# Compressed keys and values and the gates of a sparse attention layer: weights and tokens as the 256 and 512 wide moving operands of TensorE

## The edit

The eight w1 tiles join the plan: they are loaded ahead like any other weight tile and are split into halves. The streams are stored split as well, as high and low halves, ordered by place in the stride, row of 16 tokens and group, so that the 128 columns of one pair of places are contiguous; they become the stationary operand, and 256 columns of w1 move. Each stream's result has blocks and groups on the partitions, is copied to SBUF and turned by two transposes. The position embedding is written into the columns of the unused 32nd block, so its bias comes out as a column of the same product; w1 tiles of the later half run first, since the earlier half needs that column overwritten. Splitting the w1 tiles is interleaved with the chunks of the x3b normalisation. For the gates the 48 weight columns become stationary and the 512 tokens move; the sigmoid is taken on 48 x 512, and four transposes, put behind the first query tile, give the rows.

```diff
-        for name in ("a_w_in", "a_w_out", "w_kvc", "w_kvs", "w_vsw", "w_gates", "b_q", "b_z", "b_w_out"):
+        for name in ("a_w_in", "a_w_out", "w_kvc", "w_kvs", "w_vsw", "cmp_w1", "w_gates", "b_q", "b_z", "b_w_out"):
...
-        strm = [view(GROUPS * 528, GROUPS, 528) for _ in range(2)]
+        strm_at = pos[0]
+
+        strm = [[view(CMP_STRIDE // 2 * CMP_ROWS * GROUPS, CMP_STRIDE // 2, CMP_ROWS, GROUPS, mem=arena_r)
+                 for _ in range(2)] for _ in range(2)]
+        strm_all = arena_r[:, strm_at:pos[0]].bitcast(F32).rearrange("p (a n g) -> p a n g", n=CMP_ROWS, g=GROUPS)
         pe_cols = view(32)
         w2 = view(4 * P, 2, 2 * P)
         hidden_v = view(2 * GROUPS * P, 2 * GROUPS, P)
+        cmp_rows = view(2 * CMP_HID, 2, CMP_HID)
...
+        gate_cols = z_mem[:, 1, :]
...
+        def by_rows(x, j):
+
+            return x.rearrange("p (n r two) -> p r n two", r=CMP_STRIDE // 2, two=2)[:, :, :, j]
+
+        def cmp_tile(m):
+
+
+            return m // 2 % 2, 2 * (1 - m // 4) + m % 2
+
+        def pos_at(which, late):
+
+
+            row = CMP_ROWS - 2 + late
+            return ([x[:, :, row, 0] for x in strm[which]],
+                    pe_cols[:, which * 16 + 8 * late:which * 16 + 8 * late + 8])
...
-            weights_to(first["w_vsw"] + 4 + AHEAD)
-            for which in range(2):
-                for i in range(4):
-                    raw(("w1", which * 4 + i), ins["cmp_w1"][which * 4 + i], ("cmp", (which, 1)))
...
+            w.wait_ge(*at("strm_lo", 2 * GROUPS - 1))
+
+            into = [bank(("cmp", which), ("cmp_copy", which))[:, 0:CMP_HID] for which in range(2)]
+            for m in range(8):
+                which, i = cmp_tile(m)
+                n = first["cmp_w1"] + m
+                split_in(("w", n), width[n])
+                w.wait_ge(*at("pos_lo", (which, i // 2)))
+                for l in range(4):
+                    a, late = 4 * i % 8 + l, i // 2
+                    blocks = [x[:, a, late:late + NCP, :].rearrange("p n g -> p (n g)") for x in strm[which]]
+                    last = group(into[which], three(blocks, weight(n, l, 4)), start=(m // 4, m % 2, l) == (0, 0, 0),
+                                 stop=(m // 4, m % 2, l) == (1, 1, 3))
+                last.then_inc(*up("lin", n))
             for which in range(2):
-                for i in range(4):
-                    w.wait_ge(*raw_in(("w1", which * 4 + i)))
-                w1 = [raw_tile(("w1", which * 4 + i), SLOT).rearrange("p (l n) -> p l n", l=4) for i in range(4)]
-                w.wait_ge(*at("strm_a", 2 * GROUPS - 1))
-                w.wait_ge(*at("strm_v", 2 * GROUPS - 1))
-                w.wait_ge(*at("pos_in", 0))
+                b = bank(("hidden", which), ("hidden", (which, 1)))
+                w.wait_ge(*at("cmp_copy", which))
                 for hc in range(2):
-                    b = bank(("bias", which, hc), ("bias_copy", (which, hc)))
-                    b2 = bank(("hidden", which, hc), ("hidden", (which, hc)))
-                    for l in range(CMP_PAIRS):
-                        e.matmul(b[:, 0:1], w1[l // 4][:, l % 4, hc * P:(hc + 1) * P],
-                                 pe_cols[:, which * 16 + l:which * 16 + l + 1], start=l == 0, stop=l == CMP_PAIRS - 1)
-                    for l in range(CMP_PAIRS):
-                        a = 2 * l
-                        last = e.matmul(b2[:, 0:P].rearrange("p (g n) -> p g n", g=GROUPS),
-                                        w1[l // 4][:, l % 4, hc * P:(hc + 1) * P],
-                                        strm[which][:, :, a:a + CMP_STRIDE * (NCP - 1) + 1:CMP_STRIDE],
-                                        start=l == 0, stop=l == CMP_PAIRS - 1)
-                    last.then_inc(*up("cmp", (which, hc)))
+                    last = e.transpose(b[:, hc * P:(hc + 1) * P], cmp_rows[:, which, hc * P:(hc + 1) * P], ident)
+                last.then_inc(*up("cmp_turned", which))
...
-            b = bank("gates", ("gate_rows", 0))
+            b = bank("gates", ("gate_cols", 0))[0:48, :]
             split_in(("w", n), width[n])
             for c in range(DC):
                 split_in(("x3b", c), S)
-            for tb in range(TB):
-                rows = slice(tb * P, (tb + 1) * P)
-                last = group(b[:, tb * 48:(tb + 1) * 48],
-                             [x for c in range(DC) for x in three([y[:, rows] for y in act_hl[c]], weight(n, c))])
+                last = group(b, three(weight(n, c), act_hl[c]), start=c == 0, stop=c == DC - 1)
             last.then_inc(*up("lin", n))
             for c in range(DC):
                 linear(first["b_q"] + c, ("q_raw", c), act_hl, "x3b", ("q2_copy", c))
+                if c == 0:
+                    b = bank("gate_rows", ("gate_rows", 0))
+                    w.wait_ge(*at("gate_cols", 0))
+                    for tb in range(TB):
+                        last = e.transpose(b[:, tb * 48:(tb + 1) * 48], gate_cols[0:48, tb * P:(tb + 1) * P],
+                                           ident[0:48, 0:48])
+                    last.then_inc(*up("gates_turned", 0))
...
-            def normalise(key, gain, shift, r, r_key):
+            def normalise(key, gain, shift, r, r_key, beside=lambda c: None):
...
+                        beside(c)
...
-                w.wait_ge(*at("lin", n0 + n))
-                e.tensor_copy(strm[n // GROUPS][64:128, n % GROUPS, 0:S - 1],
-                              bank_of(("strm", n))[64:128, 1:S]).then_inc(*up("strm_v", n))
+                hi, lo = (x[:, :, 0:CMP_ROWS - 1, n % GROUPS] for x in strm[n // GROUPS])
+                w.wait_ge(*at("strm_hi", n))
+                for j, rows in enumerate(HALVES):
+                    last = e.tensor_tensor(lo[rows], by_rows(bank_of(("strm", n))[rows], j), hi[rows].bitcast(F32),
+                                           ALU.subtract)
+                last.then_inc(*up("strm_lo", n))
...
-            normalise("x3b", spans["b_norm"], None, r3, "x3")
+            def pos_low(which, late):
+                (hi, lo), added = pos_at(which, late)
+                w.wait_ge(*at("pos_hi", (which, late)))
+                e.tensor_tensor(lo, added, hi.bitcast(F32), ALU.subtract).then_inc(*up("pos_lo", (which, late)))
+
+            def beside(c):
+                weights_to(first["cmp_w1"] + c + AHEAD + 1)
+                if c in (2, 4):
+                    pos_low(c // 2 - 1, 0)
+
             for which in range(2):
+                pos_low(which, 1)
+            normalise("x3b", spans["b_norm"], None, r3, "x3", beside)
+            for which in range(2):
+                w.wait_ge(*at("cmp_turned", which))
                 for hc in range(2):
-                    w.wait_ge(*at("cmp", (which, hc)))
                     slot = which * 2 + hc
-                    e.tensor_copy(bias_cols[:, slot:slot + 1], bank_of(("bias", which, hc))[:, 0:1]).then_inc(
+                    at_ = hc * P + (NCP - 1) * GROUPS
+                    e.tensor_copy(bias_cols[:, slot:slot + 1], bank_of(("hidden", which))[:, at_:at_ + 1]).then_inc(
                         *up("bias_copy", (which, hc)))
...
-                copy("strm_a", n, strm[n // GROUPS][0:64, n % GROUPS, 0:S], bank_of(("strm", n))[0:64, :],
-                     ("lin", n0 + n))
+                hi = strm[n // GROUPS][0][:, :, 0:CMP_ROWS - 1, n % GROUPS]
+                w.wait_ge(*at("lin", n0 + n))
+                for j, rows in enumerate(HALVES):
+                    last = e.activation(hi[rows], by_rows(bank_of(("strm", n))[rows], j), ACT.Copy)
+                last.then_inc(*up("strm_hi", n))
...
-            normalise("x3b", None, [("lin", first["w_gates"] - 1)])
+            def pos_high(which, late, *ready):
+                (hi, _), added = pos_at(which, late)
+                copy("pos_hi", (which, late), hi, added, ("pos_in", 0), *ready)
+
+            def beside(c):
+                weights_to(first["cmp_w1"] + c + AHEAD + 1)
+                if c in (2, 4):
+                    pos_high(c // 2 - 1, 0, ("lin", first["cmp_w1"] + c - 1))
+
+            for which in range(2):
+                pos_high(which, 1)
+            normalise("x3b", None, [("lin", first["cmp_w1"] - 1)], beside)
+            for which in range(2):
+                copy("cmp_copy", which, cmp_rows[:, which, :], bank_of(("cmp", which))[:, 0:CMP_HID],
+                     ("lin", first["cmp_w1"] + 5 + 2 * which))
             for which in range(2):
                 for hc in range(2):
                     slot = which * 2 + hc
-                    w.wait_ge(*at("bias_copy", (which, hc)))
-                    e.activation(hidden[:, slot, :], bank_of(("hidden", which, hc))[:, 0:P], ACT.Gelu_apprx_tanh,
+                    w.wait_ge(*at("bias_copy", (which, 1)))
+                    e.activation(hidden[:, slot, :].rearrange("p (g n) -> p g n", g=GROUPS),
+                                 bank_of(("hidden", which))[:, hc * P:(hc + 1) * P].rearrange(
```

(20 more changed lines are left out.)

## What the kernel has to compute

```python
def compress_blocks(kv, pos_emb, w1, w2):
    B, S, G, D = kv.shape                       # 1, 512, 4 groups, 64
    chunks = kv.reshape(B, S // CMP_STRIDE, CMP_STRIDE, G, D)      # stride 16
    n_cmp = S // CMP_STRIDE - CMP_R + 1                            # 31 blocks
    blocks = jnp.concatenate([chunks[:, r:r + n_cmp] for r in range(CMP_R)], axis=2)
    blocks = blocks + pos_emb[None, None, :, None, :]
    flat = blocks.transpose(0, 1, 3, 2, 4).reshape(B, n_cmp, G, CMP_BLOCK * D)
    return jax.nn.gelu(flat @ w1) @ w2          # w1: 2048 x 256, w2: 256 x 64

def shared_kv(h, norm_g, w_kv, ...):
    kv = (rmsnorm(h, norm_g) @ w_kv).reshape(B, S, N_KV_STREAMS, N_KV_GROUPS, HEAD_DIM)
    k_c, v_c, k_s, v_s, k_w, v_w = [kv[:, :, i] for i in range(N_KV_STREAMS)]
    k_cmp = compress_blocks(k_c, cmp_pos_k, cmp_w1_k, cmp_w2_k)
    v_cmp = compress_blocks(v_c, cmp_pos_v, cmp_w1_v, cmp_w2_v)

def nsa_layer(x, kvs, norm_g, w_in, w_out):
    proj = rmsnorm(x, norm_g) @ w_in
    q = proj[..., :1024]
    gates = jax.nn.sigmoid(proj[..., 1024:1072])
    z = proj[..., 1072:]
```

## Baseline

| what | before |
|---|---|
| median of 3 runs | 3064.54 us (3062.89 to 3067.2) |
| profiled execution: its time, its span | 3068.33 us, 3066.5 us |
| PE busy | 2666.6 us, 87% |
| PEld busy | 2262.1 us, 74% |
| DVE busy | 2007.6 us, 65% |
| ACT busy | 1081.2 us, 35% |
| chain that ended last | PE 68%, DVE 22%, ACT 4%, issue 3%, DMA 3% |
| mean granted TensorE clock | 0.931 |

### Profiler output for the unedited kernel

One profiled execution on the slowest core, in us unless ns is written; L12 is line 12 of the kernel. 1 busy time (PEld: TensorE's weight loads), 2 busy tenths in 40 slices (PEclk: granted clock), 3 DMA queues, 4 the chain that ended last, 5 costly groups with the idle time before them and its releaser, 6 DMA issues.

```text
span 3066.5 us, 35260 instructions
## 1 busy us (share of the span) xinstructions
PE 2666.6 (87%) x13041; PEld 2262.1 (74%) x13041; DVE 2007.6 (65%) x4213; ACT 1081.2 (35%) x2238; POOL 424.2 (14%) x326
## 2 busy tenths in 40 slices
PE   4897669858777899999999999999998989688887
PEld 3554357758777899999999998888886788444445
DVE  5665468898889799999998775444433412555453
ACT  3434323326455333333334333222222212143342
POOL 0110000000122222234444330000000000100000
PEclk8999779979889999999999999999999977699999
DMA  6220162235578999989987662233332212000001
GB/s 223 89 77 0 43 225 83 90 108 195 179 250 293 321 314 319 313 304 308 315 307 282 237 227 93 90 97 98 95 97 74 77 57 88 0 14 14 7 21 41
DMA packets 174683, 464.96 MB, mean 152 GB/s; under 512 B 14512, under 2 KB 77488, under 8 KB 172592
## 3 DMA queue, kind: packets, MB, share of 16 engines
q1 hardware_dynamic: 122096, 284.43, 28.4%
q0 software_dynamic: 36864, 134.23, 12.2%
q10 hardware_dynamic: 15552, 44.05, 3.9%
HBM read 425.95 MB, written 36.70 MB: 151 GB/s over the span
## 4 chain that ended last, share of the span: by engine, by line
PE 68%; DVE 22%; ACT 4%; issue 3%; DMA 3%; SPq 0%; ACTq 0%; DVEq 0%
PE banks L692 56%; PE banks L806 3%; DVE weights_r L1080 2%; DVE small L1217 2%; DVE act_f L1328 2%; PE banks L735 1%; PE banks L1030 1%; DVE root_mem L1323 1%; DMA ring_mem<-in_ada_w 1%; PE banks L967 1%; DVE arena L1403 1%; PE banks L897 1%; DVE arena L1414 1%; ACT arena L1666 1%; DVE arena_r L1080 1%
## 5 line engine op out<-in xcount | busy, mean ns | idle before, releaser
L692 PE MATMUL banks<-act_r,weights_r 128*128 128x512 f32 (+1 forms) x6384 | 1363.7, 373 | 102.0 <-DVE weights_r L1080 62.4
L692 PEld LDWEIGHTS banks<-act_r,weights_r 128*128 128x128 f32 x6384 | 1188.3, 194 | 255.2 <-issue 69.6
L1080 DVE TENSOR_TENSOR weights_r<-ring_mem,weights_r 128x512 fp32r<-128x512 f32 x581 | 383.3, 702 | 393.0 <-ACT weights_r L1628 392.7
L692 PE MATMUL banks<-arena_r 128*128 128x384 f32 x3072 | 550.1, 337 | 16.4 <-DVE arena_r L1080 16.4
L692 PEld LDWEIGHTS banks<-arena_r 128*128 128x128 f32 x3072 | 535.9, 189 | 25.4 <-DVE arena_r L1080 22.5
L1628 ACT ACTIVATE weights_r<-ring_mem 128x512 fp32r<-128x512 f32 x581 | 331.3, 620 | 328.3 <-PE banks L692 300.5
L1666 ACT ACTIVATE arena<-banks 128x512 f32<-128x512 f32 (+4 forms) x266 | 139.2, 534 | 262.6 <-PE banks L692 148.1
L1628 ACT ACTIVATE arena_r<-arena 128x512 fp32r<-128x512 f32 x272 | 150.9, 619 | 211.2 <-PE banks L692 209.4
L1080 DVE TENSOR_TENSOR arena_r<-arena,arena_r 128x512 fp32r<-128x512 f32 x272 | 182.3, 727 | 19.2 <-ACT arena_r L1628 16.3
L1467 DVE SCALAR_TENSOR_TENSOR res<-banks,mod,res 128x384 f32<-128x384 f32 x256 | 144.1, 611 | 68.2 <-PE banks L692 68.2
L1217 DVE TENSOR_REDUCE small<-banks 128x1 f32<-128x128 f32 (+3 forms) x176 | 84.5, 486 | 139.5 <-PE banks L1031 109.7
(11 more groups left out here) (204 smaller groups left out, 2863.3 us busy)
## 6 DMA issues: line engine op xcount, KB each, us to landing
ring_mem<-in_peer_u SPq DMA_DIRECT2D x128, 512.0 KB, 6.2
arena<-in_peer_v SPq DMA_DIRECT2D x128, 512.0 KB, 5.2
ring_mem<-in_a_w_in SPq DMA_DIRECT2D x64, 512.0 KB, 3.6
ring_mem<-in_ada_w SPq DMA_DIRECT2D x48, 512.0 KB, 4.7
gates_scratch<-arena ACTq DMA_DIRECT2D x12, 2048.0 KB, 7.2
arena<-gates_scratch SPq DMA_DIRECT2D x32, 768.0 KB, 11.5
gelus_scratch<-arena ACTq DMA_DIRECT2D x48, 192.0 KB, 1.9
sq_mem<-gelus_scratch ACTq DMA_DIRECT2D x48, 192.0 KB, 6.0
```

The source lines that it names most:

```text
L692: last = e.matmul(out_, a, b, start=start and n == 0, stop=stop and n == len(pairs) - 1)
L1080: last = e.tensor_tensor(lo, src[:, piece], hi.bitcast(F32), ALU.subtract)
```

## Forecast, written ahead of the run

TensorE was taken to bound the kernel where the change acts, VectorE's splits the compression afterwards. Compression 32, w2 6.4, gates 7.5 and transposes 1 make 47 us against 84.6, 38 us less: 3026 us, range 3015 to 3038 us.

## On the chip

The kernel now needs 1.4% less time.

The changed kernel takes 3020.61 us (median of 4, 3017.81 to 3026.03) against 3065.39 us (median of 4, 3062.89 to 3067.2): a ratio of 0.9857, 95% interval 0.984 to 0.9874, so about 44.8 us less. The profiled execution has a span of 3016.0 us against 3066.5 us.

A forecast was written before the change was run, and what follows sets the result against it.

The forecast's parts named there:

- VectorE's splitting of the w1 tiles: Compression: splits bound it; per w1 tile two splits, one x3b scaling and one x3b split, 2.9 us, 23 us for eight.
- The compression, 32 us forecast: Compression as 96 matmuls of 256 columns: 23 us of splits, 4 us start, 5 us behind the last chunk.
- The w2 product, gates and transposes: Behind the compression: w2 part keeps 6.4 us; gates, 24 matmuls of 512 columns, 7.5 us in the sum; transposes 1 us.
- the doubled stream copies: Stream tiles before the compression: the copies run beside 5.8 us tiles and should stay hidden.
- the worst case: Eight stream tiles: strided-write copies take several times 0.7 us, holding TensorE 7 us each, 56 us more, 3083 us; slower 0.02.

## Looking back

### Why the prediction was nearly right

The forecast was 3026 us, 38 us less than before, with 3015 to 3038 us as its range; 3020.61 us were measured, 44.8 us less. The mechanism held and some terms were mis-sized. That the sum came out near is in part luck: the compression gained about 8 us more than forecast, the queries about 3 us that were not in the sum, and the stream tiles lost 5 us that were not in it either.

**Main cause.** The change pays because the same work needs far fewer matmuls on TensorE, each of which brings its own weight load. In the compression the trace has 256 before and 96 after, and TensorE is busy for 13.9 us in place of 49.7 us. Two parts of the change add up: with the gates turned alone the kernel took 13.2 us less, with the compression changed alone 32.3 us less. The largest piece that was measured apart is that 256 columns of w1 move where 128 columns of blocks moved: the whole change with the operands of the compression the other way round, 192 products of 128 columns in place of 96 of 256, took 3040.61 us, 20 us more. At a granted clock of 0.50 each of those narrow products took 213 ns, 5.1 us per w1 tile, and TensorE set the pace. The wide ones took 213 ns as well while the clock was 0.50, but there are half as many; at 1.00 TensorE needs 1.7 us per tile and waits for VectorE. The gates show the same: 96 products of 48 columns took 20.65 us, 24 of 512 columns about 7.3 us. The other 12 us of the compression's part were not taken apart; the bias products that the change folds into the others stood for 20.9 us of the chain before (5.59, 4.37, 6.96 and 3.96 us), and no run takes them away alone.

**That VectorE's splitting of the w1 tiles would set the pace, and no longer TensorE.** Right, though not from the start: in the kernel after, TensorE runs through the first five w1 tiles without a gap (8.84 us), then waits 0.70, 1.09 and 0.84 us for VectorE ahead of the last three, and the chain runs with VectorE's period from 2475.16 us on.

**The compression, 32 us forecast, 24 us measured** (from the last value product at about 2470 us to the w2 product at 2494.05 us). The forecast added 4 us for the start, 23 us for eight w1 tiles at VectorE's 2.9 us, and 5 us for the work behind the last one. The start cost 2.5 us, and the tail 5.3 us (2488.76 to 2494.05 us). The middle, 23 us, was mis-sized most: it took 16.5 us (2472.23 to 2488.76 us). Two of the eight tiles had been split under the value matmuls, so VectorE had six left to split, and its period was 2.60 us, shorter than the 2.9 us that the forecast got by adding four mean durations: a VectorE instruction can begin before the one ahead of it has ended (a split at 2480.43 us, the scaling ahead of it until 2480.51 us).

**The w2 product, gates and transposes, 6.4, 7.5 and 1 us forecast:** 6.6, about 7.3 and 0.38 us measured.

**The queries were not in the sum.** They gained about 2.8 us: 46.46 us before, about 43.7 us after. Behind the 48 column gates, at a clock of 0.50, the first query tile ran at 0.66 on average; behind the wide gates the clock is at 1.00 from the first query tile on. With the gates turned alone the queries gained the same, so it belongs to the gates' part.

**That the doubled stream copies would stay hidden beside the stream tiles was wrong.** The forecast put them at nothing. The way from the first stream tile to the last value product took 99.7 us, 5 us longer than before. At one place TensorE stands idle for 5.35 us, where it was 2.62 us before: the weight split that it needs comes, in the chain, behind two ScalarE copies and six VectorE differences. Behind that wait the clock was 0.50 until about 2398 us. The copies take 0.62 us each, so they are not slow, as the worst case feared; there are more of them in front of the weight split. The same wait, 5.35 to 5.37 us, stands in the traces of all four kernels with split streams, and 2.55 to 2.62 us in the four without, among them the one that stores the streams in the new order unsplit. So the wait comes with the split and not with the order; how much of the 5 us it costs was not tried apart.

**What did not bring the gain.** The waits for w1, 8.6 us before, looked like a sure part of it. With each w1 tile used up at once in the kernel before they vanished and the time stayed (ratio 0.9997). The clock was 0.50 for all but the first 5 us of that compression, where it had been 0.68 on average, and by the trace the longer matmuls took 3.4 of the 8.6 us back; where the rest went is open. Storing the streams by place in the kernel before made it 6.1 us faster, of which 3.7 us lie in the compression's passes.

**What stays open.** How long a run of 128 column products would take at the full clock. By the first products of such a run, about 120 ns each at a clock of 1.00, 24 would take 2.9 us, close to VectorE's period; an estimate, since spare 512 column products, one behind every six, did not raise the clock (3053.37 us).

### What to carry to other kernels

Count the matmuls, each with its own stationary tile, before the columns, and count them in the trace, where an unsplit fp32 product stands as two: where each weight tile meets fewer than 256 columns, make the operand with more columns the moving one and turn the small result, even if a copy and transposes are added behind it. When matmuls get cheaper, look for the engine that prepares their operands and sum its work per tile, leaving out the tiles prepared under earlier work; look too for what else waits behind that work on the same engine. Before counting a vanished wait as gain, see which clock the work around it was granted.

### What the runs showed of the hardware

- The price of a matmul with its 128 x 128 weight load hardly depended on the columns up to 256. At a granted clock of 0.50, which is the 1.2 GHz level, 48 columns took 215 ns (20.65 us for 96) and 128 columns the same (20.68 us for 96); even one column, in an unsplit bias pass of the kernel before, took 217 ns (6.96 us for 32). In the kernel after, 256 columns took 213 ns at 0.50 and, at 1.00 (2.4 GHz), 12 of them 1.66 us with their drain. 512 columns took 427 and 227 ns. The Trainium skill, TensorE: Matmul & The Clock Gate, section LDWEIGHTS, puts a weight load at its stationary columns over 1.2, without a term for the moving columns; that would be 107 ns here, an estimate by the page. The traces agree that the moving columns hardly matter up to 256; at the lower clock they show twice that figure per matmul.
- An unsplit fp32 product stands in the trace as two matmuls with two weight loads: the 64 products of the old compression and the 64 of its bias as 128 each.
- A stretch without any idle time was granted the lower clock for 40 us (192 split products of 128 columns, w1 stationary), and so was the old compression once its waits were gone. In the kernel after, the first 60 products of 256 columns also ran without a gap: the clock was 1.00 at their start, 0.50 from about 2473.4 to 2476.2 us, and 1.00 again from 2476.6 us on, before any wait had come. What made the difference is open.
- The unsplit matmuls of 128 columns that read at a stride took 7.21 us for 32 at mean clocks of 0.60 to 0.81, and in the kernel before with each w1 tile used up at once 1.84 us for 8 at a clock of 1.00 and 1.94 us at 0.50: nearly the same at both levels. Read contiguously they took 5.97 to 6.57 us for 32 at 0.54 to 0.61.
